# Input-projection weights laid out by tile pair, one run of bytes per partition

### What is the reference?

```
h = RMSNorm_pre(x)                              # 1024 wide
z = h @ W_in + b_in -> [q | k | v | cv_a | cv_g]   # 5 blocks of 512 columns
A = MoBA attention(q, k, v)                     # 8 heads x 64, blocks of 256 keys, top-3 + own block
C = pointwise(swish(LayerNorm(dwconv31(cv_a * sigmoid(cv_g)))))
x = x + RMSNorm_post(concat[A, C] @ W_out)
u = dwconv3(RMSNorm_pre(x) @ W_up)              # 2 x 2816 columns
x = x + RMSNorm_post((silu(u_gate) * u_val) @ W_down)
outputs: x, k, v and the last rows of both convolutions, for prompt and samples
```

### Which lines change?

The host, which lays the arrays out ahead of the launch, cuts W_in in another way. `w_z` has, for each n, partition and row k, the 128 columns of both tiles side by side, and `w_qkv` the three blocks of 512 columns, partition first. A load of wz before took one tile (x) for all 8 rows k: 8 runs of 512 B per partition. Now it takes both tiles for four rows: one run of 4 KB per partition, to one run in SBUF. A load of wq, wk or wv before took 8 runs of 2 KB per partition, now one of 16 KB. Number, bytes, order and waits of the loads are as they were, and nothing else in the kernel differs.

```diff
--- before.py
+++ after.py
@@ -267,7 +267,6 @@
 
             return P * t * (t + 1) // 2
 
-        w_in = a["w_in"][0].rearrange("(k p) n -> p k n", p=P)
         ck = a["cache_k"][0].rearrange("f k h d -> f k (h d)")
         cv = a["cache_v"][0].rearrange("f k h d -> f k (h d)")
         kn_full = [s[f"kn_full{i}"] for i in range(3)]
@@ -294,8 +293,8 @@
             sp.dma_start(xS[0:TS, :], a["x_sample"].rearrange("b t n -> (b t) n")).then_inc(s["x_loaded4"], 16)
             for t in range(4):
                 sp.dma_start(xA[:, t, :], a["x_prompt"][0, t * P:(t + 1) * P, :]).then_inc(s[f"x_loaded{t}"], 16)
-            sp.dma_start(wq[:, :, :], w_in[:, :, 0:DA]).then_inc(s["wq_loaded"], 16)
-            sp.dma_start(wk[:, :, :], w_in[:, :, DA:2 * DA]).then_inc(s["wk_loaded"], 16)
+            sp.dma_start(wq[:, :, :], a["w_qkv"][0]).then_inc(s["wq_loaded"], 16)
+            sp.dma_start(wk[:, :, :], a["w_qkv"][1]).then_inc(s["wk_loaded"], 16)
             sp.wait_ge(s["pt_loaded"], 16)
 
             def numbers_of(c):
@@ -331,16 +330,13 @@
 
             def load_wz(n):
 
-                if n < 4:
-                    columns = 4 * DA + n * P, 3 * DA + n * P
-                else:
-                    columns = [{"v": 2 * DA, "k": DA, "q": 0}[what] + i * P for what, i in TILES[2 * n - 8:2 * n - 6]]
                 if 2 <= n < 6:
                     sp.wait_ge(s["z1_done"], 4 * (n - 1))
                 elif n >= 6:
                     sp.wait_ge(s["z2_done"], 2 * n - 10)
                 for x in range(2):
-                    sp.dma_start(wz[:, n % 2, :, x, :], w_in[:, :, columns[x]:columns[x] + P]).then_inc(wz_full[n % 2], 16)
+                    rows = slice(4 * x, 4 * x + 4)
+                    sp.dma_start(wz[:, n % 2, rows, :, :], a["w_z"][n, :, rows, :, :]).then_inc(wz_full[n % 2], 16)
 
             w_up = a["w_up"][0].rearrange("(k p) n -> p k n", p=P)
 
@@ -354,7 +350,7 @@
             load_k(2)
             load_wz(1)
             load_k(3)
-            sp.dma_start(wv[:, :, :], w_in[:, :, 2 * DA:3 * DA]).then_inc(s["wv_loaded"], 16)
+            sp.dma_start(wv[:, :, :], a["w_qkv"][2]).then_inc(s["wv_loaded"], 16)
             for c in range(4, 8):
                 load_k(c)
             for c in range(4):
@@ -2012,12 +2008,18 @@
     return np.ascontiguousarray(np.asarray(v).reshape(-1, P).T)
 
 
+TILES = [(what, i) for i in range(4) for what in "vk"] + [("q", i) for i in range(4)]
+AT = {"q": 0, "k": DA, "v": 2 * DA}
+PAIRS = [(4 * DA + n * P, 3 * DA + n * P) for n in range(4)] + \
+        [tuple(AT[what] + i * P for what, i in TILES[n:n + 2]) for n in range(0, 12, 2)]
+
+
 _OUTS = [((1, TP_, D), "float32"), ((NB, NT, D), "float32"), ((1, 1, TP_, H, DH), "float32"),
          ((1, 1, TP_, H, DH), "float32"), ((1, 1, CW - 1, DA), "float32"), ((1, 1, 2, 2 * DFF), "float32"),
          ((1, NB, NT, H, DH), "float32"), ((1, NB, NT, H, DH), "float32"), ((1, NB, CW - 1, DA), "float32"),
          ((1, NB, 2, 2 * DFF), "float32")]
 OUT_NAMES = ["y_p", "y_s", "k_p", "v_p", "cv_p", "ffn_p", "k_s", "v_s", "cv_s", "ffn_s"]
-PLAIN = ["x_prompt", "x_sample", "cache_k", "cache_v", "page_table", "state_cv", "state_ffn", "w_in", "w_cv_pw",
+PLAIN = ["x_prompt", "x_sample", "cache_k", "cache_v", "page_table", "state_cv", "state_ffn", "w_cv_pw",
          "w_out", "g_post_mix", "w_up", "w_down", "g_post_ffn"]
 
 
@@ -2033,6 +2035,9 @@
     vec = [_columns(inputs["b_in"]), cvw] + [_columns(inputs[n]) for n in
            ("g_cv_ln", "b_cv_ln", "b_cv_pw", "g_pre_mix", "g_pre_ffn")] + [dw]
     arrays["consts"] = np.ascontiguousarray(np.concatenate(_tables() + vec, 1))
+    w = np.asarray(inputs["w_in"])[0].reshape(KC, P, 5 * DA).transpose(1, 0, 2)
+    arrays["w_qkv"] = np.ascontiguousarray(w[:, :, 0:3 * DA].reshape(P, KC, 3, DA).transpose(2, 0, 1, 3))
+    arrays["w_z"] = np.stack([np.stack([w[:, :, c:c + P] for c in pair], 2) for pair in PAIRS])
     return arrays
```

### Where does the old version spend its time?

The page is one execution under the profiler, slowest core; times in us unless marked ns, Lnnn a source line. Parts: engine busy times, 40 slices in busy tenths (PEclk is TensorE's granted clock), DMA queues, the critical chain, the costliest instruction groups (busy, mean ns, idle before and its releaser), DMA issues.

```text
span 1061.9 us, 19617 instructions
## 1 busy us (share of the span) xinstructions
PE 953.8 (90%) x7520; PEld 705.5 (66%) x7520; DVE 638.4 (60%) x927; ACT 443.6 (42%) x893; POOL 441.0 (42%) x401
## 2 busy tenths in 40 slices
PE   3987979898999578888999878999999999999996
PEld 3545755554455355556545578999999999667664
DVE  4586756626474482955233459888888889523224
ACT  3326537666676563552312123333333333234333
POOL 1005536757473663420001426555555455233431
PEclk9999989899899879989989989999999999999999
DMA  9897999999998794899483202222233221222222
GB/s 319 285 333 233 348 326 312 330 315 345 324 371 287 274 307 147 275 361 351 170 229 118 64 17 80 80 80 81 85 95 92 87 80 40 80 79 80 80 75 89
DMA packets 155207, 205.06 MB, mean 193 GB/s; under 512 B 10097, under 2 KB 75634, under 8 KB 155072
## 3 DMA queue, kind: packets, MB, share of 16 engines
q1 hardware_dynamic: 154619, 202.33, 57.4%
q10 hardware_dynamic: 495, 1.49, 0.5%
HBM read 198.46 MB, written 5.68 MB: 192 GB/s over the span
## 4 chain that ended last, share of the span: by engine, by line
PE 66%; SPq 12%; ACT 6%; DVE 5%; issue 5%; POOL 4%; DMA 2%; POOLq 0%; ACTq 0%; DVEq 0%
PE tp L913 7%; PE z L913 6%; PE sc L913 6%; PE z L772 6%; SPq L329 5%; SPq L316 4%; PE ob L913 4%; PE sm L913 3%; PE z L944 3%; PE z L630 3%; POOL conv L1898 3%; PE tp L944 3%; PE ob L606 3%; PE ob L944 3%; PE sc L544 3%
## 5 line engine op out<-in xcount | busy, mean ns | idle before, releaser
L1898 POOL TENSOR_TENSOR conv<-conv,prod 128x576 f32<-128x576 f32 x120 | 169.7, 1414 | 128.0 <-ACT prod L1145 113.6
L1491 DVE STREAM_TRANSPOSE kT<-kN 128x2048 f32<-128x2048 f32 x64 | 145.7, 2296 | 39.9 <-DMA kN<-in_cache_k 23.3
L1944 POOL TENSOR_TENSOR wulo<-wu,wuhi 128x2048 fp32r<-128x2048 f32 x22 | 102.3, 4648 | 14.9 <-ACT wuhi L1215 14.9
L1144 ACT ACTIVATE prod<-glu,consts 128x512 f32<-128x512 f32 x124 | 89.1, 719 | 39.5 <-POOL conv L1898 36.2
L1962 POOL TENSOR_TENSOR wdlo<-wd,wdhi 128x1024 fp32r<-128x1024 f32 x22 | 57.5, 2613 | 90.0 <-ACT wdhi L1418 90.0
L606 PE MATMUL ob<-vN,pT 128*32 128x128 f32 x2048 | 77.6, 302 | 13.4 <-DMA vN<-in_cache_v 13.1
L643 PE MATMUL z<-hT,wz 128*128 128x512 f32 x192 | 88.6, 616 | 0.0
L1802 DVE TENSOR_TENSOR fTlo<-fT,fThi 128x1152 fp32r<-128x1152 f32 x22 | 29.7, 1355 | 91.5 <-ACT fThi L1417 91.5
L606 PEld LDWEIGHTS ob<-vN,pT 128*32 128x32 f32 x2048 | 61.9, 143 | 33.3 <-issue 16.3
L544 PE MATMUL sc<-kT,qS 128*32 128x256 f32 x1024 | 68.8, 414 | 14.1 <-ACT S L1079 7.8
L1820 DVE SCALAR_TENSOR_TENSOR cvo<-ux,small,cvo 128x512 f32<-128x512 f32 x88 | 66.2, 752 | 3.1
(11 more groups left out here) (319 smaller groups left out, 2449.5 us busy)
## 6 DMA issues: line engine op xcount, KB each, us to landing
kN<-in_cache_k SPq DMA_DIRECT2D x256, 256.0 KB, 4.4
vN<-in_cache_v SPq DMA_DIRECT2D x256, 256.0 KB, 4.1
wu<-in_w_up SPq DMA_DIRECT2D x44, 512.0 KB, 4.6
wd<-in_w_down SPq DMA_DIRECT2D x22, 512.0 KB, 3.6
wz<-in_w_in SPq DMA_DIRECT2D x20, 512.0 KB, 7.4
wo<-in_w_out SPq DMA_DIRECT2D x1, 4096.0 KB, 15.0
xA<-in_x_prompt SPq DMA_DIRECT2D x4, 512.0 KB, 11.7
wq<-in_w_in SPq DMA_DIRECT2D x1, 2048.0 KB, 17.6
```

The lines of the kernel that those rows point to most:

```text
L1144: act.activation(dst[:, 0:TP_], glu[:, i, j:j + TP_], ACT.Copy, scale=w_cv[:, i, j:j + 1])
L1491: dve.transpose(kT[:, u % 4, :, :].rearrange("p c (i k) -> p i c k", i=4), kN[:, c % 3, :, :].rearrange("p i (c k) -> p i c k", k=32)).the ...
L1898: pool.tensor_tensor(conv[:, i, :], conv[:, i, :], prod[:, n % 2, :], ALU.add).then_inc(s["prod_used"], 1)
L1944: pool.tensor_tensor(wulo[f % 2][:, :, :], wu[f % 2][:, :, :, :].rearrange("p k u n -> p k (u n)"), wuhi[f % 2][:, :, :].bitcast(F32), ALU ...
```

### What were the times without the change?

| | |
|---|---|
| measured, median of 3 | 1057.46 us |
| the profiled execution | 1063.7 us, span 1061.9 us |
| PE busy | 953.8 us (90%) |
| DVE, ACT, POOL busy | 638.4, 443.6, 441.0 us |
| queue q1 (the one of SyncE's loads) | 154619 packets, 202.33 MB, 57.4% of 16 engines' span |
| packets under 2 KB | 75634, of them 10097 under 512 B |
| mean granted TensorE clock | 0.943 |

### What was expected?

Until about 340 us bytes in flight and SyncE's issuing were taken as the bound, after it TensorE. Savings of 5 + 3, less 2 for overlap, made 6 us: 1051.5 us, range 1045 to 1057.

### Did it help?

New time over old: 0.988, so faster.

| kernel | median | lowest to highest | runs |
|---|---|---|---|
| before | 1056.41 us | 1052.0 to 1058.65 | 4 |
| after | 1042.95 us | 1042.13 to 1046.22 | 4 |

The ratio is 0.988, with a 95% interval of 0.985 to 0.9911: 13.5 us faster, where about 6 had been forecast. The profiled execution took 1046.22 us, with a span of 1044.4 us (before: 1061.9). Of a later kernel, whose later weight loads ScalarE issues, one execution ran at a granted clock of 0.56 and took 1573.3 us: it is left out of that kernel's ratio but stands in its median (1034.69 us; 1034.09 without it).

A forecast was written before the change was run, and what follows sets the result against it.

The forecast's parts named there:

- the issue term: Cache stream until about 340 us: 0.38 us less issue time for each of some 14 wz loads, about 5 us.
- The transfer term: Cache stream: the wz loads' 10.5 MB take 29 us in place of 36, up to 7 us of engine time, 3 counted.
- TensorE hides more than half: Cache stream: TensorE, already full from 172 to 192 us, hides more than half of up to 7 us saved.
- a slower clock only from denser work: Part of the feared loss: TensorE's clock falls as it works more densely; 3 us lost, 1060.5 us; slower: 0.06.
- the three whole blocks of 512 columns (wq, wk, wv) bring little: Loads of wq, wk and wv: little gain, as they already ran in 2 KB runs; no size given.
- the gain lies in the stream ahead of 340 us: Until about 340 us the kernel streams the caches; after it TensorE bounds and the change does nothing.
- The feared side: Cache stream: wz loads land earlier in a burst and displace cache pages; 3 us lost, 1060.5 us; slower: 0.06.

### Why was the prediction wrong in size?

**The direction was right, the gain more than twice the forecast.** 1051.5 us (1045 to 1057) was predicted and 1042.95 measured: 13.5 us less than before, where 6 had been expected.

**The main cause.** In the two blocks of the cache stream that carry four weight loads each, SyncE, which issues all loads in one order, was the bound: 108.8 of 117.0 us went into its groups of issues, with the register operations between them. Behind a pair of weight loads with 1024 runs of 512 B each, single issues of cache pages took 3020 and 3757 ns in place of 333 and 602. The pages of V so came late, TensorE waited 3.40 and 3.38 us, and then ran at the lower clock. With one run of 4 KB per partition these long holds are gone (the longest issue of a page is 1333 ns), SyncE's groups take 94.9 us, the two waits are gone, and the two blocks are 6.8 and 6.6 us shorter: 13.4 us, where the medians are 13.5 apart. That SyncE's time and not the bytes' way is the cause was shown from both sides. With the 512 B runs kept, but issued by ScalarE, the kernel took 1034.69 us. With runs of 1 KB it took 1045.07 us, and with the same 1 KB packets, but eight issues for a pair in place of two, 1058.09, beside 1057.13 for the kernel before: the whole gain was gone.

**The step that failed: the issue term.** The prediction took 0.38 us for each of some 14 weight loads, from the median issues of a weight load (0.71 us) and of a page of K (0.33), 5 us in all. That is the load's own instruction only. Over eight weight loads those instructions gave back 1.4 us (6.5 to 5.1); the page loads behind them, which the sum did not have, gave back 12.6 (102.3 to 89.8). A median hides this: the issues of pages of K had 333 ns as median and 3020 as longest, and the longest stood in the row that was read.

**The transfer term was on the wrong path.** Up to 7 us were put down for faster DMA engines, 3 of them on the path. The rate with weight loads, 315 GB/s from 172 to 192 us, was read as that of four loads; the trace has 2,048 packets of 512 B in this stretch, two loads. The engines' time did fall. In the trace of the kernel before, up to 330 us, a 512 B packet took on average 30.1 ns and a 2 KB packet 92.8:

```
packet    count   mean    all 16 engines at that pace
512 B     20480   30.1 ns   272 GB/s
2 KB      44600   92.8 ns   353 GB/s
```

But with these packets on another queue the kernel lost nothing: 1034.69 us against 1036.83 with 4 KB runs there, whose intervals overlap. The Trainium skill, "DMA: Bandwidth & Descriptors", section "Specifications", puts the smallest transfer that reaches line rate at 512 B. In this trace the pace at 512 B is almost a quarter below that at 2 KB, and the measurement decides. The run with ScalarE's queue shows that this slower pace did not set the kernel's time; the loss arose at the issuing engine.

**"TensorE hides more than half" was wrong.** This step, that TensorE covers more than half of what the engines save, was read from a stretch in which TensorE is full (172 to 192 us), but that stretch doesn't end the block. The delay of the stream adds up over the block and comes out as one wait for V at its end. What would have told was the list of TensorE's waits for V, in place of a busy share of 90%. And the wait had a second price: for the 3.4 us that TensorE stood still, the granted clock was 0.51 in the next 4 us and 0.64 in the 4 behind, 3.4 us more. The sum had no term for this; the forecast had feared a slower clock only from denser work, and it came from the wait.

**What was right.** That the three whole blocks of 512 columns (wq, wk, wv) bring little: with the weight pairs alone in the new layout the kernel took 1042.77 us, with all of it 1042.95. That the gain lies in the stream ahead of 340 us: blocks 1 and 2 hold 13.4 us of it, block 3 took 50.0 us before and 50.2 after. The feared side, cache pages displaced by bursts, didn't come about.

**What stays open.** What holds SyncE inside an issue wasn't measured by itself. In the two blocks before the change the counts fit a limited room for runs that are issued and not yet carried out: the four long issues began with 2,122 to 2,507 runs outstanding and ended with 1,044 to 1,229, and with 512 runs per load a page's issue began with up to 1,603 outstanding and took at most 1098 ns. The start of the kernel fits less well. There the issue of the weight block wk took 8.24 us before the change, with 1,600 runs issued ahead of it, and 0.67 us after, with 704 ahead; but wk's own runs fell from 1,024 to 128 as well, and after the change the issues of three pages of K took 5.31, 4.07 and 2.25 us, though they began with only 1,096 to 1,218 runs outstanding. So a bare number of runs is not the whole rule, and where the limit lies wasn't tried. Nor was it tried what causes the shorter holds, of 1 to 2 us, that every run shows, and why TensorE's waits for V differ so much between executions (2.14 us in block 1 with the weight pairs alone in the new layout, none in the kernel after).

### What carries over to other kernels?

Where one engine issues all loads in a fixed order, add up its issue instructions over a block, by sum and longest and not by median, and compare with the block's length; if it is nearly full, look at the number of instructions and of runs, and not at the bytes alone. Make the runs long enough, or give the loads with many runs to another engine's queue, which here was worth more (1034.69 us) than the new layout (1042.77 on the same chip). And price a wait of TensorE with the slower clock behind it: here the two came to twice the wait, 6.8 us for 3.4.

### What was not expected of the hardware?

- A second issuing engine was worth 23.3 us here (1057.98 to 1034.69 us) with the same bytes and runs. The Trainium skill, "DMA: Bandwidth & Descriptors", section "Issuing engines are not separate DMA queues", states that a second issuer saves only the sequencer's time, which it calls usually small beside the transfer. The kind of saving agrees; the size doesn't, as SyncE was the bound of these blocks.
- The issue of a load can take nine times its usual 333 ns (3020) on account of the loads ahead of it, and the load's own row doesn't show why; the rows of its neighbours do.
- The cost of short runs was not in proportion to their number: on one chip 1057.98 us with 1024 runs per load, 1045.07 with 512, 1042.77 with 128.
- A busy share of 0.97 was not the DMA engines' limit: before the change they moved 320 and 328 GB/s at it in blocks 1 and 2, and 376 and 393 GB/s, at shares of 1.04 and 1.07, with the same 512 B runs issued by ScalarE.
